# Two transformer blocks on 8 cores: key weights of heads 0 and 1 placed in a later ring slot, level decays in PSUM, values ahead of g_b, rows turned in halves

## The chip, the cores and the metric

The kernel runs on the 8 cores of one Trainium2 chip. Each core computes 64 of the 512 rows of the output and the earlier rows that those depend on; the cores exchange nothing. The metric is the device time of the slowest core in microseconds, and the median of several runs is taken. Engines are named as in the profile: PE is TensorE, DVE VectorE, ACT ScalarE, POOL GpSimd, SP the engine whose queue issues most transfers.

## The reference

```python
x = first_block(x, mem, ...)          # mLSTM, pooling and memory attention, w_out, rmsnorm
p = x @ w_in_2 + b_in_2
a_u, a_v, q, k, v, r, a_low, g_a, g_b = split(p)
y_a = gelu(a_u) * mixed(layer_norm(gelu(a_v)))            # w_s over 128 tokens
log_f = log_sigmoid(a_low @ w_gate2 + b_gate) / 16
o = gla_chunked(q, k, v, log_f)                            # gated linear attention, 4 heads
y_b = rmsnorm(o) * gla_norm_g * silu(r)
m = sigmoid(g_a) * y_a + sigmoid(g_b) * y_b
h = layer_norm(alpha * x + m @ w_out_2)
f = square(relu(h @ w_ff1_2)) @ w_ff2_2
out = layer_norm(alpha * h + f)
```

## The kernel before

Everything is float32. Some products are made of three products of a high and a low part (`three`, lines 629 to 631), so their operands are split first: ACT copies the high part, DVE subtracts it for the low one. The first block of the reference takes the first 340 us or so; the change lies in what follows and in the hand-over.

The last product of the first block, `w_out_products`, fills pairs of banks with keys ("wo", b, t). "wo", 6 is ended by the second weights of w_out from `w_hi2` and `w_lo2`, which lie at A + 40 KB to A + 56 KB; between its two tiles `turn_row(0)` transposes rows of x1, `turn_row(1)` follows it, and then comes the last product ("wo", 0). The transposes of both rows use banks 2 and 3. ACT and DVE work through lists written out by hand (`w_out_operands` on either engine). ACT's list, at this place: the high part of the key weights of heads 0 and 1 (`key_weights_hi`, line 1538), four copies of bias and gate rows, `x1_turned(0)` (line 1530), `x1_turned(1)`. DVE's list: low part of the key weights of head 0, bias rows, gate rows, three small picks, `x1_lower(0)`, which frees banks 2 and 3, two folds, `x1_lower(1)`, the low part of head 1.

The second block runs on streamed weights. Its 34 loads, numbered 0 to 33 in the order of `own_list`, go to 16 KB places of a ring (`place_of`, list `RING`), 2 MB each (the last four 1 MB); SP issues them in order, each as soon as the load before it in its place has been used (`load_own`). Loads 2 and 3 are a_u, 4 and 5 a_v, 6 and 7 g_a, 8 and 9 r, 10 and 11 g_b, 12 and 13 v2, 14 and 15 w_out2, 16 to 23 ff1, 24 to 33 ff2. The places from A + 40 KB (place 5) and from `TURNED` (places 6 and 7) hold key weights and turned x1 first: loads from 12 on (`LATE`) wait until the keys of head 3 are done, loads from 18 on (`LAST_PLACE`) until the weighted x1 is done.

PE's order in the second block stands at the end of its program: queries, a_low, keys, gate logits, a_u, a_v, keys, g_a, scores of the past and of six levels, r, weighted x1, g_b, mixer, values, w_out2, layer norm, ff1 in four parts, ff2 in four parts, layer norm. Matmuls of streamed weights have line 1052 (`rows_product`), those of the values line 1200, of a_v line 1131. A bank is taken by PE when the engine that read its last contents has freed it (`take`, `free`); `full` waits for PE, `drained` for the reader. `keep_warm` is a number of matmuls on constants.

The level decays (`level_decay`, 128 x 1536) are subtracted by DVE, put through exp by ACT and multiplied on k and q by DVE. In the gated step, ACT squares the rows o, POOL takes rstd, DVE multiplies o by rstd and R (which holds silu(r) * sigmoid(g_b)), PE turns four tiles (`turn_own`), DVE makes `m_t` in eight pieces, PE multiplies by w_out2. The residual is added by 16 matmuls (line 1073) after the first of two weight blocks. `row_stats` and the layer norm have the same form: DVE, PE, DVE, POOL, DVE, PE, DVE.

Of the kernel before, what the change touches and what calls it, by code (L numbers as in the profile page):

```python
# [99 lines left out]
def own_list():  # L100
# [13 lines left out]
    for name, c0 in (("a_u", 0), ("a_v", D), ("g_a", low0 + THIN), ("r", 4 * D), ("g_b", low0 + THIN + D), ("v2", 3 * D)):  # L114
        stream(name, "w_in_2", c0, D)
# [8 lines left out]
def two_blocks(nc, a, out, m_spill):  # L124
# [42 lines left out]
    for i in (1, 0):  # L167
# [117 lines left out]
             for h, o in enumerate((56, 64, 40, 48))]  # L285
# [9 lines left out]
    LEVEL_E = at("level_decay", [P, LEVELS, H, OWN], A + 56 * K1)  # L295
# [47 lines left out]
    with ctx:  # L343
# [53 lines left out]
        v_var, vhat_done, u_gated, o_squared, m_ready = (sem(s) for s in ("sg_v_var", "v_hat", "u_gated", "o_squared", "m_t"))  # L397
        half_var, row_var, h1_ready, h2_done = sem("half_row_mean_var"), sem("row_var"), sem("h1_t"), sem("h2_done")
# [150 lines left out]
        place_of = [9, 8, 0, 1, 3, 2, 4, 9, 0, 1, 3, 2]  # L549
        LATE = len(place_of)  # L550
        place_of += [5, 6, 4, 9, 0, 1]
        LAST_PLACE = len(place_of)
        place_of += [(7, 10, 3, 2, 5, 6, 4, 9, 0, 1)[(i - LAST_PLACE) % 10] for i in range(LAST_PLACE, len(streams))]
# [36 lines left out]
        def when_done(key, ready, k):  # L590

            return (ready, 1) if k < KC - 1 else (bank_free[turn[key][0]], 1)
# [9 lines left out]
        def each_token(c):  # L602

            return VC[:, c:c + KC].unsqueeze(2).to_broadcast([P, KC, OWN])

# [6 lines left out]
        def _(pe):  # L612
# [447 lines left out]
            def when(key, ready, x, k):  # L1060

                if k < KC - 1:
                    pe.wait_ge(ready, k + 1)
                else:
                    drained(pe, key)
                return x[:, k, :]

            def residual(dst, x):

                pe.wait_ge(alpha_set, 1)  # L1070
                for j in range(4):
                    for e in range(2):
                        pe.matmul(dst[half(e), tile_of(j)], x(4 * e + j), ALPHA_I[:, :], start=False, stop=False)
# [45 lines left out]

            def mixer_values():  # L1120
# [27 lines left out]
            def level_products():  # L1148

                pe.wait_ge(level_qk, 2)  # L1150
# [78 lines left out]
            keys(0, 1)  # L1229
            drained(pe, "q2")  # L1230
# [4 lines left out]
            keys(1, 1)  # L1235
# [8 lines left out]
            turn_own(AU, 4, 6, "u_t")  # L1244
            rows_product("g_b", 3, own_x, B_GB)
            mixer()
            gla_values()
            keep_warm(WARM_O, 2)
            for i in range(2): drained(pe, ("o", i))
            turn_own(ON, 4, 6, "o_t")  # L1250
            rows_product("w_out2", 7, lambda k: when("o_t", m_ready, MT_, k), between=lambda dst: residual(dst, lambda k: X1O[:, k, half(1)]))
            keep_warm(WARM_STATS, 2)
            row_stats(0)
            keep_warm(WARM_NORM, 2)
            drained(pe, "w_out2")
            turn_own(XN1, 4, 1, "h1_t")
# [14 lines left out]
        def _(act):  # L1271
# [260 lines left out]
            def key_weights_hi(h):  # L1532
# [3 lines left out]
                if h == 2:  # L1536
                    full(act, ("wo", 0, 1))
# [117 lines left out]
            keys(0)  # L1655
            b = full(act, "q_t")
# [12 lines left out]
            keys(1)  # L1669
# [3 lines left out]
            act.activation(LEVEL_E[:, :, :, :], LEVEL_E[:, :, :, :], ACT.Exp, scale=1 / TEMP).then_inc(level_exp, 1)  # L1673
# [27 lines left out]
            b = full(act, "g_b")  # L1701
            ins = act.activation(GB[:, :], b[:, :], ACT.Sigmoid)
            free(ins, "g_b")
            for i in range(2):
                b = full(act, ("o", i))
                act.activation(ON[:, 256 * i:256 * i + 256], b[:, 0:DV], ACT.Square, scale=1 / 16,
                               accum_out=OSQ[:, i:i + 1]).then_inc(o_squared, 1)
            for g in range(FF + 1):
# [12 lines left out]
        def _(dve):  # L1721
# [592 lines left out]
            for l in range(LEVELS):  # L2314
                n, left, right = level_halves(l)
                cum = CUM[:, :, LAST].rearrange("p h (b t) -> p h b t", t=2 * n)
                to = LEVEL_E[:, l, :, :].rearrange("p h (b t) -> p h b t", t=2 * n)
# [9 lines left out]
            dve.wait_ge(level_exp, 1)  # L2327

            for n, (to, src) in enumerate(((LEVEL_K, K2[:, :, LAST]), (LEVEL_Q, QO[:, :, :]))):
                if n: dve.wait_ge(level_qk, n)  # L2330
                dve.tensor_tensor(to[:, :, :, :], LEVEL_E[:, :, :, :], src.unsqueeze(1).to_broadcast([P, LEVELS, H, OWN]),
                                  ALU.mult).then_inc(level_qk, 1)
# [40 lines left out]
            drained(dve, "r")  # L2373
            drained(dve, "g_b")
            link(dve.tensor_tensor(R[:, :], R[:, :], GB[:, :], ALU.mult))

# [11 lines left out]

            dve.wait_ge(rstd_done, R_O)
# [4 lines left out]
            b = full(dve, "o_t")  # L2394
            drained(dve, "u_t")
            for k in range(KC):
                dve.scalar_tensor_tensor(MT_[:, k, :], turned_rows(b)[:, k // 4, k % 4, :], col(C_GN + k), YA[:, k, :],
                                         ALU.mult, ALU.add).then_inc(*when_done("o_t", m_ready, k))

            def row_stats(n, key):  # L2400
# [6 lines left out]
                free(dve.tensor_copy(STAT[:, 0:2], s[:, 0:2]), ("stats", n))  # L2407
                drained(dve, ("stats", n))
                link(dve.tensor_tensor(STAT[:, 2:3], MV[:, 0:1], STAT[:, 0:1], ALU.subtract))
                dve.scalar_tensor_tensor(STAT[:, 1:2], STAT[:, 2:3], STAT[:, 2:3], STAT[:, 1:2], ALU.mult, ALU.add).then_inc(row_var, 1)  # L2410
# [4 lines left out]
            ins = dve.tensor_scalar(XN1[:, :], b[:, :], STAT[:, 0:1], RST[:, 0:1], ALU.subtract, ALU.mult)  # L2415
            free(ins, "w_out2")
            b = full(dve, "h1_t")
# [291 lines left out]
```

## Time and profile before

| | us |
|---|---|
| three runs: median, lowest, highest | 543.56, 542.32, 544.45 |
| profiled execution, its own time | 541.26 |
| its span on the slowest core of the page | 539.1 |
| spans of the 8 cores, shortest and longest | 528.0, 539.3 |
| PE busy | 515.6 (96%) |
| DVE, ACT, POOL busy | 311.4, 227.8, 36.0 |
| HBM read | 111.98 MB |

The slices of the page show PE busy nearly everywhere. The mean busy share of the DMA engines is high from about the 25th of 40 slices on, with one low slice among them. The chain that ended last is PE for 82% and DMA for 11% of the span. The shares are those of the whole span; for the second block the same views were read from 325 us on.

### The profile page before, as it was taken

Reading aid. Unit: us, or ns where it says so; the run is one execution under the profiler, and the core shown is the slowest. Engines: PE = TensorE matmul, PEld = TensorE weight load, DVE = VectorE, ACT = ScalarE, POOL = GpSimd, SP = SyncE. Lnnn points to the kernel's source line nnn. Section 1 sums busy time; section 2 is a strip of 40 time slices with the busy share of each in tenths; the row PEclk is TensorE's granted clock in tenths of the full one; section 3 lists DMA queues with packets and bytes.
Section 4 is the critical chain, followed back from the end, with each engine's and each line's share of the span. In section 5 each row is a group of like instructions: output and inputs, shape, how many; then the busy total and the mean of one; then the engine's idle time right before and its main releaser. Section 6 shows DMA issues by size and latency. Waiting matters only on the chain.

```text
span 539.1 us, 6830 instructions; the slowest of 8 cores (528.0 to 539.3 us)
## 1 busy us (share of the span) xinstructions
PE 515.6 (96%) x2769; PEld 382.3 (71%) x2769; DVE 311.4 (58%) x443; ACT 227.8 (42%) x301; POOL 36.0 (7%) x62
## 2 busy tenths in 40 slices
PE   6799999999999999999999999999999999999964
PEld 5786888888888888888888887863766945533321
DVE  2469767787877876677899768555248222300002
ACT  3577557547744316735355346455343210011000
POOL 0033101000000010000000102100001002000000
PEclk9999999999999999999999999999999999999998
DMA  7795677570422221320286667999949999999992
GB/s 187 223 336 223 164 285 188 95 218 3 154 80 79 78 79 33 111 94 23 103 273 193 115 225 239 329 349 324 338 136 311 306 318 337 306 362 337 343 382 84
DMA packets 14271, 112.69 MB, mean 209 GB/s; under 512 B 2076, under 2 KB 2908, under 8 KB 5536
## 3 DMA queue, kind: packets, MB, share of 16 engines
q1 hardware_dynamic: 12080, 101.21, 54.4%
q0 software_dynamic: 1792, 10.76, 10.0%
q8 instruction: 22, 0.36, 0.3%
q10 hardware_dynamic: 368, 0.28, 0.2%
q14 instruction: 9, 0.07, 0.1%
HBM read 111.98 MB, written 0.27 MB: 208 GB/s over the span
## 4 chain that ended last, share of the span: by engine, by line
PE 82%; DMA 11%; DVE 3%; SPq 1%; issue 1%; ACT 1%; POOL 0%; POOLq 0%; DVEq 0%
PE bank L629 19%; PE bank L631 19%; PE bank L630 19%; PE bank L1052 12%; DMA own_w<-in_w_own 6%; DMA w_raw_vm<-in_w_blocks 3%; PE bank L1131 3%; PE bank L724 2%; DMA w_raw<-in_w_blocks 2%; PE bank L840 2%; PE bank L1200 1%; SPq L2527 1%; DVE w_lo L1732 1%; PE bank L1087 1%; PE bank L1214 1%
## 5 line engine op out<-in xcount | busy, mean ns | idle before, releaser
L629 PE MATMUL bank<-act_t_hi,w_hi 128*128 128x512 f32 x224 | 88.0, 393 | 0.0
L631 PE MATMUL bank<-act_t_hi,w_lo 128*128 128x512 f32 x224 | 87.3, 390 | 0.0
L630 PE MATMUL bank<-act_t_lo,w_hi 128*128 128x512 f32 x224 | 87.2, 389 | 0.0
L1732 DVE TENSOR_TENSOR w_lo<-w_raw,w_hi 128x2048 fp32r<-128x2048 f32 (+2 forms) x25 | 46.4, 1864 | 34.5 <-ACT w_hi L1290 23.5
L631 PEld LDWEIGHTS bank<-act_t_hi,w_lo 128*128 128x128 f32 x224 | 42.0, 188 | 8.9
L630 PEld LDWEIGHTS bank<-act_t_lo,w_hi 128*128 128x128 f32 x224 | 42.1, 188 | 8.5
L629 PEld LDWEIGHTS bank<-act_t_hi,w_hi 128*128 128x128 f32 x224 | 42.1, 188 | 8.5
L2403 DVE BATCH_NORM_STATS2 bn<-bank 128x6 f32<-128x512 f32 x2 | 1.4, 700 | 70.0 <-PE bank L1052 70.0
L1290 ACT ACTIVATE w_hi<-w_raw 128x2048 fp32r<-128x2048 f32 (+1 forms) x19 | 33.7, 1773 | 8.4 <-PE bank L631 7.0
L1052 PE MATMUL bank<-own_w,hidden_t 128*64 128x512 f32 x128 | 28.7, 596 | 4.9 <-DMA own_w<-in_w_own 4.9
L1052 PE MATMUL bank<-own_w,h_t 128*64 128x512 f32 x128 | 28.1, 594 | 0.5 <-DVE h_t L2419 0.5
L1052 PE MATMUL bank<-own_w,x_t_chunk 128*64 128x512 f32 x128 | 28.3, 595 | 0.0
L629 PE MATMUL bank<-w_hi,y_left_hi 128*128 128x512 f32 x72 | 28.2, 392 | 0.0
L631 PE MATMUL bank<-w_hi,y_left_lo 128*128 128x512 f32 x72 | 28.1, 390 | 0.0
L630 PE MATMUL bank<-w_lo,y_left_hi 128*128 128x512 f32 x72 | 28.0, 389 | 0.0
L1052 PEld LDWEIGHTS bank<-own_w,hidden_t 128*64 128x64 f32 x128 | 8.9, 137 | 23.3 <-issue 17.3
L1884 DVE SCALAR_TENSOR_TENSOR qk<-bank,vector_columns_sb,qk 128x511 f32<-128x511 f32 (+2 forms) x24 | 17.9, 748 | 8.2 <-ACT qk L1480 7.6
L1052 PEld LDWEIGHTS bank<-own_w,h_t 128*64 128x64 f32 x128 | 9.8, 137 | 16.8 <-issue 16.2
L1052 PEld LDWEIGHTS bank<-own_w,x_t_chunk 128*64 128x64 f32 x128 | 8.8, 137 | 17.0 <-issue 17.0
L1712 ACT ACTIVATE relu_rows<-bank 128x512 f32<-128x512 f32 x4 | 2.4, 598 | 42.6 <-PE bank L1052 42.6
L1501 ACT ACTIVATE y_left_hi<-y 128x1024 fp32r<-128x1024 f32 x9 | 9.4, 1053 | 22.1 <-PE bank L631 16.7
L629 PE MATMUL bank<-act_t_hi,k_w_hi 128*128 128x256 f32 x64 | 18.6, 290 | 0.0
(395 smaller groups left out, 1106.4 us busy)
## 6 DMA issues: line engine op xcount, KB each, us to landing
own_w<-in_w_own SPq DMA_DIRECT2D x30, 2048.0 KB, 19.6
w_raw<-in_w_blocks SPq DMA_DIRECT2D x19, 1024.0 KB, 5.8
w_vo_sums<-in_vo_quadrants POOLq DMA_DIRECT2D x4, 1024.0 KB, 7.9
w_out_sums<-in_wo_quadrants POOLq DMA_DIRECT2D x4, 1024.0 KB, 9.2
own_w<-in_w_own SPq DMA_DIRECT2D x4, 1024.0 KB, 35.4
w_vo_sums<-in_vo_quadrants SPq DMA_DIRECT2D x3, 1024.0 KB, 6.0
residual<-in_x SPq DMA_DIRECT2D x4, 512.0 KB, 12.2
w_out_sums<-in_wo_quadrants SPq DMA_DIRECT2D x2, 1024.0 KB, 8.8
```

Of the source, the lines that this page charges most:

```text
L629: pe.matmul(dst, lh, rh, start=start, stop=False, skip_group_check=onto)
L630: pe.matmul(dst, lh, rl, start=False, stop=False, skip_group_check=onto)
L631: return pe.matmul(dst, ll, rh, start=False, stop=stop, skip_group_check=onto)
L724: last = pe.transpose(dst[:, tile_of(i)], src(i), IDENT[:, :])
L840: last = pe.matmul(dst[:, c:c + P + 1], PP[h % 2][:, w:w + P], V[:, i, h, :], start=i == 0, stop=i == j)
L1052: last = pe.matmul(dst[half(e), :], x, w[:, kk, 512 * e:512 * e + 512], start=fresh and k == 0, stop=bool(end) and k == KC - 1)
L1087: last = pe.matmul(dst[0:6 * THIN, :], LOW_W[:, k, :], x[:, k, :], start=k == 0 and x is TH, stop=k == KC - 1 and x is TL)
L1131: last = pe.matmul(dst[i][:, :], X1O[:, k, :], w[:, kk, 512 * i:512 * i + 512], start=False, stop=k == KC - 1)
L1290: act.activation(WH[slot_of(n)][:, c0:w], raw_of(n)[:, c0:w], ACT.Copy).then_inc(w_hi, 1)
L1501: act.activation(wo_left(x)[0][:, :, :], wo_left_of(x), ACT.Copy).then_inc(x_hi, 1)
L1732: return dve.tensor_tensor(dst, src, hi.bitcast(f32), ALU.subtract)
L1884: ins = dve.scalar_tensor_tensor(QK[:, c, back:S], b[:, 0:S - back], col(C_CW + 8 * (3 - back) + c), QK[:, c, back:S], ALU.mult, ALU.add)
```

## The change

- The key weights of heads 0 and 1 lie at A + 40 KB to A + 56 KB (place 5), those of heads 2 and 3 at A + 56 KB to A + 72 KB. ACT's copy for head 0 waits for ("wo", 6, 1) in its new home; before, the copy for head 2 waited for ("wo", 0, 1).
- PE computes the second half of the keys of head 1 ahead of the gate logits instead of after a_v, and ACT copies them out ahead of the turned q. Load 8 goes to place 5 as soon as they are done; the places of the later loads are renumbered.
- The level decays lie in banks 0, 1 and 7. Their exp is three instructions, and the products with k and q are six of 512 columns instead of two of 1536.
- v2 is loaded and multiplied ahead of g_b, and the mixer stands between them. ACT squares o ahead of the sigmoid of g_b, which is cut in two; DVE multiplies o by rstd and silu(r) first, and by sigmoid(g_b) in halves afterwards.
- The turned rows ahead of w_out2 and of ff1 go through two banks in halves. The residual stands ahead of w_out2. `WARM_O` matmuls fall away.
- In the row statistics DVE reads two values from the bank, and the copy comes after them.

```diff
...
-    for name, c0 in (("a_u", 0), ("a_v", D), ("g_a", low0 + THIN), ("r", 4 * D), ("g_b", low0 + THIN + D), ("v2", 3 * D)):
+    for name, c0 in (("a_u", 0), ("a_v", D), ("g_a", low0 + THIN), ("r", 4 * D), ("v2", 3 * D), ("g_b", low0 + THIN + D)):
...
-             for h, o in enumerate((56, 64, 40, 48))]
+             for h, o in enumerate((40, 48, 56, 64))]
...
-    LEVEL_E = at("level_decay", [P, LEVELS, H, OWN], A + 56 * K1)
...
+        gb_sigmoid, on_ready = sem("gate_b_half_sigmoid"), sem("o_gated_half")
+        ln1_rows = sem("ln1_rows_first_half")
...
-        place_of = [9, 8, 0, 1, 3, 2, 4, 9, 0, 1, 3, 2]
+        place_of = [9, 8, 0, 1, 3, 2, 4, 9]
+        EARLY_KEYS = len(place_of)
+        place_of += [5, 0, 1, 3, 2]
...
-        place_of += [5, 6, 4, 9, 0, 1]
+        place_of += [6, 4, 9, 5, 0]
...
-        place_of += [(7, 10, 3, 2, 5, 6, 4, 9, 0, 1)[(i - LAST_PLACE) % 10] for i in range(LAST_PLACE, len(streams))]
+        place_of += [(7, 10, 1, 3, 2, 6, 4, 9, 5, 0)[(i - LAST_PLACE) % 10] for i in range(LAST_PLACE, len(streams))]
...
         def loads_of(i):
...
         def when_done(key, ready, k):
...
-            return (ready, 1) if k < KC - 1 else (bank_free[turn[key][0]], 1)
+            return (bank_free[turn[key, k // 2 % 2][0]], 1) if k in (5, 7) else (ready, 1)
...
+        def half_turned(b, k):
...
+            return b[:, 0:256].rearrange("p (j e t) -> p e j t", e=2, t=OWN)[:, k // 4, k % 2, :]
...
         def turned_rows(b):
...
         def each_token(c):
...
+        def level_decay(i):
...
+            return bank[(0, 1, 7)[i]][:, :].rearrange("p (l h t) -> p l h t", l=2, h=H)
...
         def level_halves(l):
...
             def when(key, ready, x, k):
...
-                if k < KC - 1:
-                    pe.wait_ge(ready, k + 1)
+                if k in (5, 7):
+                    drained(pe, (key, k // 2 % 2))
...
-                    drained(pe, key)
+                    pe.wait_ge(ready, min(k + 1, 6))
...
-            def residual(dst, x):
+            def residual(dst, x, begin=False):
...
-                        pe.matmul(dst[half(e), tile_of(j)], x(4 * e + j), ALPHA_I[:, :], start=False, stop=False)
+                        pe.matmul(dst[half(e), tile_of(j)], x(4 * e + j), ALPHA_I[:, :], start=begin and j == 0, stop=False)
...
             def own_x(k):
...
+            def turn_half(src, i, b, key):
...
+                dst = take(b, (key, i))
+                for j in range(2):
+                    last = pe.transpose(dst[:, tile_of(j)], src[:, tile_of(2 * i + j)], IDENT[:, :])
+                give(last, (key, i))
...
             def mixer_values():
...
             def level_products():
...
-                pe.wait_ge(level_qk, 2)
+                pe.wait_ge(level_qk, LEVELS)
...
+            keys(1, 1)
...
             mixer_values()
-            keys(1, 1)
...
             rows_product("g_a", 6, own_x, B_GA)
...
+            gla_values()
+            mixer()
             rows_product("g_b", 3, own_x, B_GB)
-            mixer()
-            gla_values()
-            keep_warm(WARM_O, 2)
-            for i in range(2): drained(pe, ("o", i))
-            turn_own(ON, 4, 6, "o_t")
-            rows_product("w_out2", 7, lambda k: when("o_t", m_ready, MT_, k), between=lambda dst: residual(dst, lambda k: X1O[:, k, half(1)]))
+            w_out2 = take(7, "w_out2")
+            residual(w_out2, lambda k: X1O[:, k, half(1)], begin=True)
+            for i in range(2):
+                pe.wait_ge(on_ready, i + 1)
+                turn_half(ON, i, (6, 5)[i], "o_t")
+            rows_product("w_out2", 7, lambda k: when("o_t", m_ready, MT_, k), onto=w_out2, end="w_out2")
...
+            pe.wait_ge(ln1_rows, 1)
+            turn_half(XN1, 0, 1, "h1_t")
...
-            turn_own(XN1, 4, 1, "h1_t")
+            turn_half(XN1, 1, 5, "h1_t")
...
                 if h == 0:
...
-                if h == 2:
-                    full(act, ("wo", 0, 1))
+                    full(act, ("wo", 6, 1))
...
             def w_out_first_lefts():
...
+            keys(1)
...
-            keys(1)
...
-            act.activation(LEVEL_E[:, :, :, :], LEVEL_E[:, :, :, :], ACT.Exp, scale=1 / TEMP).then_inc(level_exp, 1)
+            for i in range(LEVELS // 2):
+                act.activation(level_decay(i), level_decay(i), ACT.Exp, scale=1 / TEMP).then_inc(level_exp, 1)
...
-            b = full(act, "g_b")
-            ins = act.activation(GB[:, :], b[:, :], ACT.Sigmoid)
-            free(ins, "g_b")
...
+            b = full(act, "g_b")
+            act.activation(GB[:, 0:DV], b[:, 0:DV], ACT.Sigmoid).then_inc(gb_sigmoid, 1)
+            free(act.activation(GB[:, DV:], b[:, DV:], ACT.Sigmoid), "g_b")
...
-                to = LEVEL_E[:, l, :, :].rearrange("p h (b t) -> p h b t", t=2 * n)
+                to = level_decay(l // 2)[:, l % 2, :, :].rearrange("p h (b t) -> p h b t", t=2 * n)
...
-            dve.wait_ge(level_exp, 1)
...
-            for n, (to, src) in enumerate(((LEVEL_K, K2[:, :, LAST]), (LEVEL_Q, QO[:, :, :]))):
-                if n: dve.wait_ge(level_qk, n)
-                dve.tensor_tensor(to[:, :, :, :], LEVEL_E[:, :, :, :], src.unsqueeze(1).to_broadcast([P, LEVELS, H, OWN]),
-                                  ALU.mult).then_inc(level_qk, 1)
+            for to, src in ((LEVEL_K, K2[:, :, LAST]), (LEVEL_Q, QO[:, :, :])):
+                for i in range(LEVELS // 2):
+                    dve.wait_ge(level_exp, i + 1)
+                    dve.tensor_tensor(to[:, 2 * i:2 * i + 2, :, :], level_decay(i), src.unsqueeze(1).to_broadcast([P, 2, H, OWN]),
+                                      ALU.mult).then_inc(level_qk, 1)
...
-            drained(dve, "r")
-            drained(dve, "g_b")
-            link(dve.tensor_tensor(R[:, :], R[:, :], GB[:, :], ALU.mult))
...
+            drained(dve, "r")
...
-            b = full(dve, "o_t")
+            for i in range(2): drained(dve, ("o", i))
+            for i in range(2):
+                c = slice(256 * i, 256 * i + 256)
+                if i == 0:
+                    dve.wait_ge(gb_sigmoid, 1)
+                else:
+                    drained(dve, "g_b")
+                dve.tensor_tensor(ON[:, c], ON[:, c], GB[:, c], ALU.mult).then_inc(on_ready, 1)
...
-                dve.scalar_tensor_tensor(MT_[:, k, :], turned_rows(b)[:, k // 4, k % 4, :], col(C_GN + k), YA[:, k, :],
+                b = full(dve, ("o_t", k // 2 % 2))
+                dve.scalar_tensor_tensor(MT_[:, k, :], half_turned(b, k), col(C_GN + k), YA[:, k, :],
...
             def row_stats(n, key):
...
-                free(dve.tensor_copy(STAT[:, 0:2], s[:, 0:2]), ("stats", n))
+                link(dve.tensor_tensor(STAT[:, 2:3], MV[:, 0:1], s[:, 0:1], ALU.subtract))
+                dve.scalar_tensor_tensor(STAT[:, 1:2], STAT[:, 2:3], STAT[:, 2:3], s[:, 1:2], ALU.mult, ALU.add).then_inc(row_var, 1)
+                free(dve.tensor_copy(STAT[:, 0:1], s[:, 0:1]), ("stats", n))
...
-                link(dve.tensor_tensor(STAT[:, 2:3], MV[:, 0:1], STAT[:, 0:1], ALU.subtract))
-                dve.scalar_tensor_tensor(STAT[:, 1:2], STAT[:, 2:3], STAT[:, 2:3], STAT[:, 1:2], ALU.mult, ALU.add).then_inc(row_var, 1)
...
-            ins = dve.tensor_scalar(XN1[:, :], b[:, :], STAT[:, 0:1], RST[:, 0:1], ALU.subtract, ALU.mult)
+            for i in range(2):
+                c = slice(256 * i, 256 * i + 256)
+                ins = dve.tensor_scalar(XN1[:, c], b[:, c], STAT[:, 0:1], RST[:, 0:1], ALU.subtract, ALU.mult)
+                if i == 0: ins.then_inc(ln1_rows, 1)
...
-            b = full(dve, "h1_t")
...
-                dve.tensor_scalar(H1T[:, k, :], turned_rows(b)[:, k // 4, k % 4, :], col(C_L1G + k), col(C_L1B + k),
+                b = full(dve, ("h1_t", k // 2 % 2))
+                dve.tensor_scalar(H1T[:, k, :], half_turned(b, k), col(C_L1G + k), col(C_L1B + k),
...
-            drained(pool, "o_t")
+            drained(pool, ("o_t", 1))
...
-            for i in range(7, LATE): load_own(i)
+            for i in range(7, EARLY_KEYS): load_own(i)
+            full(sp, ("k2", 1))
+            for i in range(EARLY_KEYS, LATE): load_own(i)
...
```

## Rows read from the trace of the kernel before

**Rows 1.** Spans and clocks of the cores, the two longest.
```profile
core 4: 539.1 us, clock 0.996
core 6: 539.3 us, clock 0.992
```
**Rows 2.** Core 6, chain of waits, from 325 us: start us, us, what.
```profile
383.23 0.12 PE bank L630
...
450.42 2.43 PE bank L1214 x20
...
457.79 0.87 PE bank L1073 x16
...
496.46 33.85 DMA own_w<-in_w_own
530.35 1.96 PE bank L1052 x8
```
**Rows 3.** Core 6, TensorE in order: start us, us, line, what [idle before, releaser].
```profile
10.23 0.36 PE L629 MATMUL bank<-mem_t_hi,w_hi 128*128 128x256 f32 x1 [3.21 <-DVE mem_t_lo L2256]
...
334.31 1.16 PE L724 MATMUL bank<-ident,residual 128*128 128x128 f32 x8 [0.52 <-DVE act_t_lo L1732]
...
418.82 0.35 PE L629 MATMUL bank<-scores_t_hi,x_hi 128*128 128x256 f32 x1 [0.27 <-issue]
...
454.13 3.65 PE L1052 MATMUL bank<-own_w,m_t 128*64 128x512 f32 x16 [0.47 <-DVE m_t L2397]
...
467.26 13.95 PE L1052 MATMUL bank<-own_w,h_t 128*64 128x512 f32 x64 [0.53 <-DVE h_t L2419]
...
505.47 7.04 PE L1052 MATMUL bank<-own_w,hidden_t 128*64 128x512 f32 x32
```
**Rows 4.** Core 6, waits of TensorE: us in total, times, longest.
```profile
PE bank L1052 <- DMA own_w<-in_w_own: 5.2, 4, 2.2
```
**Rows 5.** Core 6, three windows; at the end clock, DMA share, GB/s.
```profile
10.00:20.00 10.00, 8.47 (x48) 8.14 (x48) 4.84 (x8) 4.51 (x8) 0.00 (x0) 0.66 0.99 247
380.00:400.00 20.00, 20.00 (x140) 16.58 (x140) 5.91 (x16) 8.47 (x9) 0.74 (x2) 1.00 0.54 194
480.00:500.00 20.00, 20.00 (x97) 6.91 (x95) 0.00 (x0) 3.53 (x6) 0.00 (x0) 1.00 1.01 336
```
**Rows 6.** Core 6, DMA issues of the sync queue in order.
```profile
333.83 0.33 SPq L2522 DMA_DIRECT2D own_w<-in_w_own  x1
...
397.18 0.80 SPq L2522 DMA_DIRECT2D own_w<-in_w_own  x2
```
**Rows 7.** Those issued at 397.18, median us to landing: first alone, both.
```profile
own_w<-in_w_own SPq DMA_DIRECT2D x1, 2048.0 KB, 10.8
...
own_w<-in_w_own SPq DMA_DIRECT2D x2, 2048.0 KB, 14.4
```
**Rows 8.** Core 6, ScalarE in order.
```profile
325.29 2.00 ACT L1538 ACTIVATE k_w_hi<-own_w 128x1024 fp32r<-128x1024 f32 x2
...
328.48 0.63 ACT L1581 ACTIVATE bias_rows_hi_lo<-bias_rows_raw 32x512 fp32r<-32x512 f32 x1
...
330.63 1.09 ACT L1530 ACTIVATE act_t_hi<-bank 128x512 fp32r<-128x512 f32 x2 [0.21 <-PE bank L724]
...
381.94 0.60 ACT L1666 ACTIVATE v_hat<-bank 128x512 f32<-128x512 f32 x1 [10.16 <-PE bank L1131]
```
**Rows 9.** Core 6, VectorE in order.
```profile
329.74 1.22 DVE L1732 TENSOR_TENSOR k_w_lo<-own_w,k_w_hi 128x1024 fp32r<-128x1024 f32 x1
330.99 0.68 DVE L1732 TENSOR_TENSOR bias_rows_hi_lo<-bias_rows_raw,bias_rows_hi 16x512 fp32r<-16x512 f32 x1
...
333.49 1.27 DVE L1732 TENSOR_TENSOR act_t_lo<-bank,act_t_hi 128x512 fp32r<-128x512 f32 x2
...
402.16 1.76 DVE L2331 TENSOR_TENSOR level_q<-level_decay,q_own_t 128x1536 f32<-128x1536 f32 x1
...
408.91 1.53 DVE L2351 TENSOR_TENSOR level_scores<-bank,level_masks 64x512 f32<-64x512 f32 x2 [0.86 <-PE bank L1157]
```

## The prediction

> **What bounds the kernel now.** I read the cores first: 4 and 6 end last, with hardly any low clock [rows 1]. All numbers below are core 6's. The chain of waits ends in a transfer: the last load of the ring is issued at 496.46, lands 33.85 later at 530.3, and 8 matmuls of 1.96 us follow [rows 2]. So the reader should look at the stream of loads, not at PE's share. PE starts the second quarter of ff2 at 505.47 and three quarters of 7.04 us are left: without waits it would end at 526.6 [rows 3], while it does end at 532.3. The wait view books 5.2 us of that as waiting for streamed weights [rows 4]. The stream itself runs at 336 GB/s with the DMA engines full in a late window, 6.2 us for 2 MB, but at 194 GB/s and a share of 0.54 in 380 to 400 [rows 5]: it is dry there, because loads 12 and 13 may only be issued at 397.18, when the keys are done [rows 6]. The first of the two lands 10.8 us after that; the two have a median of 14.4, so the second needs 18.0 and lands at 415.6 [rows 7]. The end is therefore set by two things that lie within 6 us: the stream after its dry stretch, and PE's own sum.
>
> **The free place: what it brings.** After the change loads 8 to 12 are issued ahead of the dry stretch (five instead of four), so that load 13 is the first to be issued after the keys of head 3. With PE unchanged it lands 10.8 us after 397.15, at 407.9, instead of at 415.6 [rows 6, 7]: the whole stream behind it comes 7.7 us earlier. The waits of the later loads in their new places come at the same points of PE's program or are covered by three and more loads in flight, so I cost the renumbering at nothing; a place that came free late would cost what the stream then stands still. By the stream alone the end falls from 532.3 to 524.6.
>
> **The new wait on ("wo", 6, 1): what it costs.** This is the part that I weigh most. ACT copies the high key weights of heads 0 and 1 at 325.29 [rows 8]. The bank for which it must now wait is full at 333.8: SP issues a load on the same condition at 333.83 [rows 6]. Queued behind it on ACT are four copies of bias and gate rows and `x1_turned(0)`; queued behind the low part of head 0 on DVE are bias, gate rows, picks and `x1_lower(0)`, which alone frees banks 2 and 3 for PE's `turn_row(1)`. PE already waits 0.52 us for it, until 334.31 [rows 3]. The new times: ACT's high part of head 0 ends at 334.9 and that of head 1 at 335.9 (2.00 for both [rows 8]); the two bias copies, at 0.65 each (328.48 is the second, 330.4 the end of the fourth, [rows 8]), end at 337.2, the gate rows at 338.5 and the first turned half at 339.1. DVE makes the low part of head 0 from 334.95 (1.22), then waits for the bias rows and starts their low part at 337.2 instead of 330.99, a shift of 6.2; the rest of its list to `x1_lower(0)` took 2.5 us (330.99 to 333.49 [rows 9]) and takes it again. So `turn_row(1)` starts at 340.5 instead of 334.31, and everything of PE behind it is 6.2 us late. Nothing hides this: PE takes its work in order, and the last product of w_out stands behind the turn. Bounds: 5.5 if the picks overlap better, 6.7 if ACT's copies are spaced wider.
>
> PE then stands still for 6.7 us, twice as long as anywhere in this trace. In the start of core 6 a gap of 3.21 us [rows 3] was followed by a window with a mean granted clock of 0.66 of full [rows 5]: at the two levels of 1.2 and 2.4 GHz that is 6.8 us at the lower one. I expect the drop here too. Some of the low stretch falls into the gap itself; the part on the 5.4 us product behind it costs half its length. From nothing (no drop) to 3.4 us (all 6.8 on work); I take 1.9, as the larger part of a 6.8 us stretch, 3.8, on work. The page "TensorE: Matmul & The Clock Gate" of the Trainium skill (section "HAM oscillation — how this bites in real kernels") says that gaps of PE make the array fall back to the low clock and that the next burst starts cold; by it the delay is 8.1, without it 6.2.
>
> **Keys of head 1 moved ahead.** 24 matmuls at 0.12 us [rows 2], 2.9 us in all, leave the place behind a_v, where they hid the freeing of bank 4 by ACT: `v_hat` runs from 381.94 for 0.60 [rows 8], and PE went straight on with another bank. The keys of head 2 need that bank at once, so PE waits about 0.35 us (nothing to 0.6). The gate chain starts 2.9 us later; its results, the decays, are wanted only after the keys of head 3, and both engines on it idle for some 10 us in between (ACT 10.16 ahead of `v_hat` [rows 8]). ACT's copy ahead of q_t runs as late as the keys do, 0.6 us, and half of it was waited for before: nothing more than 0.3.
>
> **Level decays in PSUM.** DVE writing a bank is in no row. The twelve subtractions lie in a stretch in which DVE is idle. The products: 2 x 1.76 become 6, and 128 x 512 from a bank takes 0.69 elsewhere, 0.6 apart: 3.5 to 3.9 [rows 9]. Two things cover them: they end at 403.9, and DVE, after the work that follows them, still idles 0.86 us ahead of the level masks at 408.91 [rows 9]. Cost zero; beyond about 0.5 us each further one would fall on the weighted x1, where PE already waits 0.27 [rows 3].
>
> **Values ahead of g_b, halves, statistics.** Before, PE stands at `keep_warm` and two short waits from 450.42 to 454.13 [rows 2, 3] while ACT, POOL, DVE and PE pass o along. After, that chain lies under the mixer and g_b (10.3 us of PE). What is left behind g_b: half a sigmoid 0.4, half a product 0.45, two turns 0.45, one piece of `m_t` 0.4, together 1.75 us, in the first half of which the residual (0.87 us [rows 2]) is done that stood inside w_out2. PE's saving: 3.7 + 0.87 - 1.8 = 2.7 us. The layer norm ahead of ff1 loses one step of 0.19 and half of the rows' 0.8, of which `keep_warm` gives back some: 0.6 us. PE's own sum falls by 3.3, to 523.3. Its price if the cover of g_b were gone would be the same 2.7. The statistics at the end save 0.2, and that is on the path.
>
> **The sum.** PE is later by 6.2 + 1.9 + 0.35 = 8.45 at the point that releases load 13. The stream ends at 530.3 - 7.7 + 8.45 = 531.05, and the last 8 matmuls (1.96) end at 533.0. PE's own sum is 523.3 + 8.45 = 531.75, so the stream is still what ends last, by 1.2. That is 0.7 later than 532.3; less 0.2 at the tail, 0.5 us slower. The profiled execution took 541.26, 2 us more than its span; the median of the runs is 543.56, so the same step gives 544.1. About 0.5% (2.7 us) is what a measurement of this kernel can tell from no change.
>
> **Rivals.**
> 1. The wait on ACT does not reach PE (another order of release than I read): PE is not late, load 13 gives its full 7.7, PE's sum ends at 523.3 and the stream at 524.6. Change -7.7 - 0.2 + 0.35 = -7.6: 536.0. For it: the whole rest of the change is a saving. Against it: four rows of three engines that chain without a gap. Chance 0.10.
> 2. The wait bites but the clock holds, as it did on most cores at shorter gaps: PE late by 6.55, change -1.4: 542.2. Chance 0.12.
> 3. The other side: the level decays in banks. If DVE or ACT takes about 0.7 us more for each of the six products, 4 us, all beyond 0.5 lands on level masks, scores and weighted x1. PE's own sum becomes 531.75 + 3.5 = 535.2 and is then the bound, 2.3 above the forecast, with 0.5 to 1 for the later release of load 18: 547.0. It decides from 0.1 us per product on. Against it: products read from a bank take no longer in this trace. Chance 0.12.
> 4. The forecast, 0.66, with its own range of 542 to 546.
>
> **How the numbers follow.** Predicted is the forecast, 544.1. The bounds of its costs (clock 0 to 3.4, stall 5.5 to 6.7, bank 0 to 0.6) and the spread of the runs give 541 to 546.5; with rival 3 the range is 540.9 to 547.2, and rival 1 is left out. Faster by over 0.5% means under 540.8: rival 1 and a little of rival 2, 0.13. Slower by over 0.5% means above 546.3: rival 3 and the upper tail of the forecast, 0.21. Within: 0.66.
>
> **What would show it.** ACT idle for 8 us ahead of the high key weights with PE as releaser; a gap of 6 to 7 us on PE ahead of the second `turn_row`, released by `act_t_lo`; a lower clock in the slice around 340 us; load 13 landing about where it did before although it is the first after the keys; g_b ending some 1.8 us ahead of w_out2; PE waiting for streamed weights in ff2 by about as much less as PE is late. It would be wrong if the gap is under 3 us, if the stream is dry at another place, or if the matmuls of the weighted x1 start later than the stall explains.

## The result, and the profile after

Over 22 runs of each kernel the changed one has a median of 545.67 us and the one before 544.54 us; runs that were disturbed are left out of the ratio, which is 1.003 (95% interval 1.0017 to 1.0044). In a second comparison (16 runs of the kernel before) it is 1.0046 (1.0027 to 1.0064). The change makes the kernel slower by 0.3 to 0.5%, 1.6 to 2.5 us, where the prediction said 0.5 us. That is at the edge of what such a measurement can tell from no change.

The profiled execution took 547.70 us, 2 us above the median. The cores of the changed kernel that end last, in the form of [rows 1]:

```profile
core 0: 545.9 us, clock 0.982
core 4: 545.8 us, clock 0.985
```

I read core 4. One thing has to be known first: its last product ahead of the stall ends at 337.35, 3.55 us later than the 333.80 of core 6 before. I don't count that as the change's doing: up to there both run the same instructions, and the changed kernel's other execution, e0 below, is at this place at 333.27. So 3.55 is taken off where the two are compared. e0 needs no such care.

TensorE in order (start us, us, engine and line, what, [idle before it, releaser]), core 4 of the changed kernel; the rows answer to [rows 3]:

```profile
333.55 1.04 PE L735 MATMUL bank<-ident,residual 128*128 128x128 f32 x8
...
344.12 1.94 PE L735 MATMUL bank<-ident,residual 128*128 128x128 f32 x8 [6.77 <-DVE act_t_lo L1754]
345.72 0.78 PE L640 MATMUL bank<-w_hi,y_left_hi 128*128 128x512 f32 x1
346.29 0.63 PE L641 MATMUL bank<-w_lo,y_left_hi 128*128 128x512 f32 x1
...
348.38 0.39 PE L640 MATMUL bank<-w_hi,y_left_hi 128*128 128x512 f32 x1
...
397.26 0.36 PE L640 MATMUL bank<-act_t_hi,k_w_hi 128*128 128x256 f32 x1
...
430.68 0.35 PE L640 MATMUL bank<-scores_t_hi,x_hi 128*128 128x256 f32 x1 [0.28 <-issue]
...
444.21 3.67 PE L1218 MATMUL bank<-own_w,score_weighted_x_t 128*64 128x256 f32 x32 [0.44 <-ACT score_sums L1721]
...
462.62 1.04 PE L1084 MATMUL bank<-alpha_ident,x_t_chunk 128*64 128x128 f32 x16
463.83 0.77 PE L1135 MATMUL bank<-ident,o_gated_rows 128*128 128x128 f32 x4 [0.17 <-DVE o_gated_rows L2419]
464.81 7.09 PE L1063 MATMUL bank<-own_w,m_t 128*64 128x512 f32 x32 [0.21 <-DVE m_t L2423]
```

The second `turn_row` stands 6.77 us behind its predecessor's work instead of 0.52, and the matmuls behind it take 0.63 instead of 0.39 until 348.4. Between the weighted x1 and w_out2 there are three short waits (0.44, 0.17, 0.21) where `keep_warm` and the longer stand were.

What PE waits for comes from the two engines that the prediction walked through. ScalarE and VectorE of the same core, in order; they answer to [rows 8, 9]:

```profile
337.47 2.00 ACT L1559 ACTIVATE k_w_hi<-own_w 128x1024 fp32r<-128x1024 f32 x2 [8.54 <-PE bank L642]
339.50 0.63 ACT L1601 ACTIVATE bias_rows_hi<-bias_rows_raw 16x512 fp32r<-16x512 f32 x1
...
341.99 1.06 ACT L1552 ACTIVATE act_t_hi<-bank 128x512 fp32r<-128x512 f32 x2
```

```profile
338.56 1.23 DVE L1754 TENSOR_TENSOR k_w_lo<-own_w,k_w_hi 128x1024 fp32r<-128x1024 f32 x1 [5.18 <-ACT k_w_hi L1559]
340.81 0.68 DVE L1754 TENSOR_TENSOR bias_rows_hi_lo<-bias_rows_raw,bias_rows_hi 16x512 fp32r<-16x512 f32 x1 [1.03 <-ACT bias_rows_hi_lo L1602]
...
343.30 1.27 DVE L1754 TENSOR_TENSOR act_t_lo<-bank,act_t_hi 128x512 fp32r<-128x512 f32 x2
...
412.24 1.88 DVE L2352 TENSOR_TENSOR level_k<-bank,k 128x512 f32<-128x512 f32 x3
414.04 1.88 DVE L2352 TENSOR_TENSOR level_q<-bank,q_own_t 128x512 f32<-128x512 f32 x3
...
420.77 1.53 DVE L2372 TENSOR_TENSOR level_scores<-bank,level_masks 64x512 f32<-64x512 f32 x2 [0.73 <-PE bank L1175]
```

ScalarE sits idle for 8.54 us in front of the high key weights until PE has finished the product in its bank; the first half of VectorE's `act_t_lo`, the low part that frees the banks for the second turn, is ready at 343.9. It starts 9.8 us behind the 333.49 of before, 3.55 of them from this core's later start. The six level products, now with one operand in a bank, take 3.7 us in all against 3.5 before, and VectorE still waits ahead of the masks, 0.73 instead of 0.86 [rows 9].

Waits of TensorE (us in total, times, longest), core 4; the first stood at 0.5 before, the second at 5.2 [rows 4], the third is new:

```profile
PE bank L735 <- DVE act_t_lo L1754: 6.8, 1, 6.8
...
PE bank L1063 <- DMA own_w<-in_w_own: 2.9, 3, 2.0
...
PE bank L1218 <- ACT score_sums L1721: 0.4, 1, 0.4
```

And the stretches of the same core (busy us of PE, its weight loads, VectorE, ScalarE, GpSimd; then granted clock, DMA share, GB/s), to be held against [rows 5]:

```profile
337.00:344.00 7.00, 0.35 (x2) 0.00 (x0) 4.32 (x9) 5.48 (x8) 0.00 (x0) 0.82 1.01 433
344.00:349.00 5.00, 4.88 (x17) 4.29 (x18) 4.29 (x6) 1.20 (x2) 0.00 (x0) 0.57 0.69 292
...
437.00:445.00 8.00, 7.56 (x66) 6.96 (x66) 1.09 (x2) 0.97 (x2) 0.00 (x0) 1.00 0.96 223
```

The clock fell inside the gap and stayed low behind it: 0.18 of 7 us and 0.43 of 5 us, both times two, are 6.8 us at 1.2 GHz. The third row is a stretch in which the stream runs at two thirds of the 336 GB/s of [rows 5]; it comes back below.

### The profile page after: what moved, and what is told of

Read it like the earlier page. It is cut to its first block, busy times and chain, and to the rows that moved or that the text cites. A ratio compares the mean times of both kernels' runs of the same rounds, so it can differ in the third digit from the quotient of the medians.

```text
span 545.9 us, 6803 instructions; the slowest of 8 cores (532.9 to 545.9 us)
## 1 busy us (share of the span) xinstructions
PE 517.2 (95%) x2749; PEld 384.4 (70%) x2749; DVE 312.0 (57%) x449; ACT 228.5 (42%) x304; POOL 35.8 (7%) x62
## 3 DMA queue, kind: packets, MB, share of 16 engines
q0 software_dynamic: 1792, 10.76, 10.2%
## 4 chain that ended last, share of the span: by engine, by line
PE 83%; DMA 11%; DVE 2%; SPq 2%; ACT 1%; issue 1%; POOLq 0%; POOL 0%; DVEq 0%; ACTq 0%
PE bank L640 19%; PE bank L642 19%; PE bank L641 19%; PE bank L1063 12%; DMA own_w<-in_w_own 6%; DMA w_raw_vm<-in_w_blocks 3%; PE bank L1149 3%; PE bank L735 2%; DMA w_raw<-in_w_blocks 2%; PE bank L851 2%; PE bank L1218 1%; SPq L2556 1%; DVE w_lo L1754 1%; PE bank L1098 1%; PE bank L1120 1%; PE bank L1232 1%
```

## The experiments

The kernels were timed in three groups, each beside the kernel before on the same chip (medians of before 541.99, 541.31 and 543.81 us), so ratios are compared and not microseconds of different groups.

**The wait alone (e1).** The kernel before, with nothing but the new wait:

```diff
                 if h == 0:
                     act.wait_ge(own_loaded[place_of[0]], 16)
+                    full(act, ("wo", 6, 1))
```

> The kernel before, with one line added: ScalarE's high key weights of head 0 wait for ("wo", 6, 1). Theory (the wait costs PE 6.2 us of stall and about 1.9 us of low clock, and the stream of loads hangs on the keys that come 8.1 us later): 7.5 to 8.5 us slower than before, a ratio of 1.014 to 1.016, a gap of 6.7 us on PE ahead of the second turn_row, load 12 issued 8 us later. Rival (the wait is hidden and the change lost its gain elsewhere): within 1 us of before.

Measured: median 549.18, ratio 1.0118 (1.007 to 1.0166), 6 to 7 us slower and so less than the 7.5 to 8.5 expected, though the interval reaches over both. The wait view of its slowest core names the same releaser with the same time, and TensorE in order shows the same slow turn:

```profile
PE bank L724 <- DVE act_t_lo L1733: 6.8, 1, 6.8
```

```profile
342.52 1.94 PE L724 MATMUL bank<-ident,residual 128*128 128x128 f32 x8 [6.77 <-DVE act_t_lo L1733]
344.12 0.78 PE L629 MATMUL bank<-w_hi,y_left_hi 128*128 128x512 f32 x1
344.69 0.63 PE L630 MATMUL bank<-w_lo,y_left_hi 128*128 128x512 f32 x1
```

One line is enough for the whole stall and the whole low stretch. It costs a little less at the end than at its place: from the keys' load to the last landing this execution needs 130.9 us against 133.1 before (the table below).

**The key split behind what PE waits for (e2).** The changed kernel, with the copies of heads 0 and 1 moved behind `x1_turned(0)` on ScalarE and the low part of head 0 behind the two last folds on VectorE. The wait is still there, but the copies that PE's turn needs no longer stand behind it:

```diff
                 act.wait_ge(vo_lo, wo_count(M4))
-                key_weights_hi(0)
-                key_weights_hi(1)
...
                 x1_turned(0)
+                key_weights_hi(0)
+                key_weights_hi(1)
                 x1_turned(1)
...
-                key_weights_lo(0)
...
                 wo_last_fold(6, 1)
+                key_weights_lo(0)
                 x1_lower(1)
```

> The changed kernel, with the high key weights of heads 0 and 1 behind x1_turned(0) in ScalarE's list and the low part of head 0 behind the folds of ("wo", 6) in VectorE's list; nothing else. Theory (the wait costs because of what is queued behind it): the gap on PE ahead of the second turn_row falls from 6.8 to under 0.6 us, the clock stays up there, load 13 is issued about 8 us earlier, and the kernel is 6 to 8 us faster than before (ratio 0.985 to 0.989). Rival (the early place brings little, or the level decays in banks cost): the gap goes, but the time stays within 2 us of before.

Measured: 534.36, ratio 0.9857 (0.9828 to 0.9886). TensorE of core 5 in order, and ScalarE of the same core, where the wait has shrunk to 2.18 us:

```profile
334.25 1.04 PE L735 MATMUL bank<-ident,residual 128*128 128x128 f32 x8
```

```profile
334.51 2.01 ACT L1559 ACTIVATE k_w_hi<-own_w 128x1024 fp32r<-128x1024 f32 x2 [2.18 <-PE bank L642]
```

The turn has no idle time ahead of it, and the clock of all cores is 0.992 and more. With the stall gone the rest of the change is worth 7 to 8 us. The wait for streamed weights is down to 1.0 us:

```profile
PE bank L1063 <- DMA own_w<-in_w_own: 1.0, 2, 0.5
```

**The same without the early place (e3).** e2 with the ring order of before, one load fewer ahead of the keys of head 3:

```diff
-        place_of += [5, 0, 1, 3, 2]
+        place_of += [0, 1, 3, 2]
         LATE = len(place_of)
-        place_of += [6, 4, 9, 5, 0]
+        place_of += [5, 6, 4, 9, 0, 1]
...
```

> The kernel e2_late_key_split, with the order of places of the kernel before: no load goes to place 5 until the keys of head 3 are done, so four loads instead of five are issued ahead of the dry stretch. Theory (the stream sets the end, and a load more ahead of the dry stretch is what the change brings): back to the time of before, within 1 us, with PE waiting 7 to 9 us for streamed weights in ff2 although it comes to ff1 some 3 us earlier. Rival (PE's own sum sets the end, and its shorter chains bring the gain): 3 us faster than before, as fast as e2 or nearly.

Measured: 541.41, ratio 0.9992 (0.9964 to 1.002). Everything that e2 won is gone, 7.0 us in the same group. So without the early place nothing of the gain is left, as the prediction's account of the stream had it; how much the place brings by itself, e5 shows below. But PE waits for the stream for less than the 7 to 9 us that I expected, 5.0 us on the slowest core and 2.6 to 7.7 on the others:

```profile
PE bank L1063 <- DMA own_w<-in_w_own: 5.0, 4, 2.5
```

**The gap filled (e4).** The changed kernel with 26 small matmuls of ones into bank 4, which is free there, inside the gap; the wait stays. This parts the stall from the low clock:

```diff
+                pe.wait_ge(bank_free[4], uses[4])
+                for _ in range(26):
+                    pe.matmul(bank[4][:, 0:P], ONES[:, :], ONES[:, :], start=True, stop=True)
                 turn_row("x1T", x1_done, 1)
```

> The changed kernel, with 26 matmuls on constants into bank 4 ahead of the second turn_row, which fill the gap of 6.8 us. Theory (part of the delay is the low clock after the gap): the granted clock stays at full level there, turn_row takes 1.0 instead of 1.9 us, and the kernel is 1.5 to 2.5 us faster than the changed one, a ratio to before of 0.999 to 1.000. Rival (the low stretch costs nothing that reaches the end): as the changed kernel, 1.003.

Measured: 541.92, ratio 0.9996 (0.9975 to 1.0018). TensorE of core 5:

```profile
339.98 1.16 PE L735 MATMUL bank<-ident,residual 128*128 128x128 f32 x8 [0.98 <-DVE act_t_lo L1757]
```

The turn still starts at 340, but takes 1.16 and not 1.94 us. Against the changed kernel's 1.003 and 1.0046 the clock is worth 0.34 to 0.5%, 1.8 to 2.7 us, though these ratios are of different groups.

**The changed kernel again (e0).**

> The changed kernel once more, beside the others of this call on the same chip. Theory and rival alike: a ratio of 1.000 to 1.006 to before; it is here so that the next three are read against it.

Measured: 543.66, ratio 1.0046 (1.0027 to 1.0064). Its slowest core, 3, is the cleanest execution to hold against core 6 before. TensorE, the first load behind the keys of head 3, and the end of the chain of waits:

```profile
340.04 1.94 PE L735 MATMUL bank<-ident,residual 128*128 128x128 f32 x8 [6.77 <-DVE act_t_lo L1754]
```

```profile
405.28 0.33 SPq L2551 DMA_DIRECT2D own_w<-in_w_own  x1
```

```profile
501.90 30.35 DMA own_w<-in_w_own
532.30 1.96 PE bank L1063 x8
```

The load that the keys of head 3 release is issued 8.10 us later than the 397.18 of [rows 6]; the last 8 matmuls start 1.95 us later than the 530.35 of [rows 2].

**The ring part alone (e5).** The kernel before with the early keys, the new ring order, the level decays in banks and the late split of e2; values, g_b and the halves stay as before. The place of the two calls is the diff's core:

```diff
             keys(0, 1)
+            keys(1, 1)
...
             mixer_values()
-            keys(1, 1)
```

> The kernel before with the ring part of the change alone (key weights of heads 0 and 1 in place 5, keys of head 1 early, load 8 early, level decays in banks), and the key weights split late as in e2_late_key_split. Left out are values ahead of g_b, the halves, the residual ahead and the statistics. Theory (two bounds lie close: with the stream 7.7 us earlier PE's own sum, 526.6 on core 6 of before, ends last): 4.5 to 6 us faster than before, a ratio of 0.989 to 0.992, and 1.5 to 3 us slower than e2; PE waits under 1.5 us for streamed weights in ff2. Rival (the stream alone sets the end): as fast as e2, 0.986.

Measured: 535.79, ratio 0.9907 (0.9883 to 0.9931). The chain of waits of its slowest core ends in matmuls with no transfer among them, and no row of its wait view has a streamed weight:

```profile
504.31 1.02 PE bank L1078 x16
505.34 20.62 PE bank L1057 x96
525.99 0.71 DVE bn L2407
```

With the early place and PE's chains of before, PE alone is the bound. **The rest alone (e7)** is the kernel before with the other half of the change: values ahead of g_b, the rows turned in halves, the residual ahead of w_out2, the shorter statistics.

```diff
-    ... ("g_a", low0 + THIN), ("r", 4 * D), ("g_b", low0 + THIN + D), ("v2", 3 * D)):
+    ... ("g_a", low0 + THIN), ("r", 4 * D), ("v2", 3 * D), ("g_b", low0 + THIN + D)):
```

> The kernel before with the other part of the change alone: values ahead of g_b in loads and in PE's program, rows turned in halves, the residual ahead of w_out2, the statistics. Places and key weights as before. Theory (PE comes to ff1 about 2.7 us earlier and waits for the stream instead, which ends when it did): 0 to 0.7 us faster than before, a ratio of 0.9985 to 1.000, and 2 to 3 us more waiting for streamed weights in ff2. Rival (PE's own sum sets the end): 2.5 to 3.5 us faster, 0.994.

Measured: 540.22, ratio 0.999 (0.9977 to 1.0002): nothing that can be told from no change. PE saves its time (from the keys' load to ff1 67.41 us against 70.08 before), and stands waiting for the stream instead: 5.4 us on the slowest core against 5.2 on before's, and 4.9 against 3.7 on the mean of the eight cores, less than the 2 to 3 more that I expected. TensorE of core 0:

```profile
513.87 3.65 PE L1058 MATMUL bank<-own_w,hidden_t 128*64 128x512 f32 x16 [3.02 <-DMA own_w<-in_w_own]
518.80 7.10 PE L1058 MATMUL bank<-own_w,hidden_t 128*64 128x512 f32 x32 [1.28 <-DMA own_w<-in_w_own]
```

Together with the early place it does count: e2, which has both parts, stands at 0.9857 and (e8) 0.9867, e5 at 0.9907, in part in different groups. That is 0.4 to 0.5%, 2.2 to 2.7 us, about what PE saves there; the intervals of the three just touch.

**The mixer ahead of the values (e6, e9).** The new wait of 0.44 us for `score_sums` suggested a swap in e2:

```diff
-            gla_values()
             mixer()
+            gla_values()
```

> The kernel e2_late_key_split with the mixer ahead of the values, so that ScalarE's copy of the score sums lies under the mixer. In the trace of the changed kernel PE waits 0.44 us for that copy. Theory: the wait goes, and POOL's rstd of o still lies under g_b; PE's own sum falls by 0.4, and the time by 0 to 0.4 us against e2. Rival (the squares and rstd now end behind g_b): 0.5 to 1 us slower than e2.

Measured: 536.76, ratio 0.9907 (0.9872 to 0.9942). The wait for `score_sums` is gone, and a longer one has come. The wait view of TensorE, and the row of VectorE that stands behind it, both of core 3:

```profile
PE bank L1202 <- issue: 2.0, 1, 2.0
```

```profile
433.04 0.69 DVE L2391 TENSOR_TENSOR w_s_t<-w_s_t,causal_to_own 128x512 f32<-128x512 f32 x1 [1.81 <-DMA b_s_all<-in_b_s_own]
```

The mixer's first matmuls (line 1202) need the masked `w_s_t`. The step that masks it starts only when `b_s_all` has landed and ends at 433.73, and PE goes on at 433.84, so I read the wait that the view books as "issue" as one for this step; with the mixer moved to the front it lies on PE's path. The theory missed this wait, and the rival named another cause. Both kernels were run once more in the third group:

> The kernel e2_late_key_split again, as the measure for the mixer's place on the same chip: a ratio of 0.984 to 0.989 to before.

> The kernel e6_mixer_first again, since its ratio in one call can't be held against that of e2 in another. Theory (only the wait of 0.44 us for the copy of the sums is taken away): within 0.5 us of e8. Rival (the values behind the mixer put squares and rstd behind g_b): 1 us and more slower than e8, with a longer gap on PE ahead of w_out2.

Measured: e2's kernel 538.02, ratio 0.9867 (0.9849 to 0.9885); e6's kernel 537.74, ratio 0.9887 (0.9863 to 0.991). The intervals overlap; the swap brings nothing that the runs show, and the second execution of e6's kernel has the same wait of 2.0 us. The kernel of e2 is faster than both the one before and the changed one, by 1.3 to 1.4% against the one before.

## Why the prediction held, and where its terms were off

Two distances tell the sum's terms apart: A, from the start of the second turn to the load released by the keys of head 3 (PE's work, the same instructions in the same number), and B, from there to the landing of the last load (the stream).

| execution, core | turn starts | load issued | A | last load lands | B |
|---|---|---|---|---|---|
| before, 6 | 334.31 | 397.18 | 62.87 | 530.31 | 133.1 |
| wait alone (e1), 0 | 342.52 | 407.75 | 65.23 | 538.62 | 130.9 |
| changed, 4 | 344.12 | 409.04 | 64.92 | 537.03 | 128.0 |
| changed again (e0), 3 | 340.04 | 405.28 | 65.24 | 532.25 | 127.0 |
| gap filled (e4), 5 | 339.98 | 403.00 | 63.02 | 530.14 | 127.1 |
| late split (e2), 5 | 334.25 | 397.44 | 63.19 | 523.60 | 126.2 |
| late split, old places (e3), 4 | 335.37 | 398.54 | 63.17 | 530.56 | 132.0 |
| rest alone (e7), 0 | 335.33 | 398.20 | 62.87 | 528.86 | 130.7 |

**The new wait.** Predicted: PE still for 6.7 us, 6.2 us late. Measured: a gap of 6.77; the turn starts 344.12 - 334.31 = 9.81 later, less 3.55 is 6.26, and in e0, whose last product ends at 333.27, 340.04 - 334.31 + 0.53 = 6.26 too. The chain over ScalarE, its bias and gate rows and VectorE is the one foretold, step by step in the rows above. e1 shows that this wait is the cause, e2 that PE stands still for nothing once the steps it needs no longer queue behind it. Rival 1, that the wait doesn't reach PE, falls.

**The clock.** Predicted 1.9 (0 to 3.4). In the table A is 62.9 to 63.2 where the clock held and 64.9 to 65.2 where it fell: 2.0 to 2.4 us. Over all eight cores it is 62.86 before, 63.0 in e4, and 64.5 to 65.8 in the two executions of the changed kernel, so 1.6 to 2.9 us. e4, whose gap is as wide but filled, has the A of the kernels without a gap. So rival 2, the clock that holds, falls; e4 makes its case by hand, and its ratio's interval (1.4 us faster to 1.0 slower) ends where rival 2 stood. The page "TensorE: Matmul & The Clock Gate" of the Trainium skill (section "HAM oscillation — how this bites in real kernels") says that a burst behind a long wait begins at the low clock; this trace agrees, with 1.94 us for a turn that otherwise takes 1.04.

**Bank 4 behind a_v.** Predicted 0.35. The first matmul of the keys at 397.26 starts with no idle time ahead of it, and A of e2 is at most 0.3 above before's, with all its small differences: the term is about 0. With it PE's delay at the key point was to be 8.45; it is 6.26 + 2.0 = 8.3 in core 4, and 409.04 - 397.18 - 3.55 gives the same 8.3.

**The stream.** This is the step that failed in its size: "the whole stream behind it comes 7.7 us earlier". Load 13 does land where it should, at 418.94 - 3.55 = 415.4 against the 415.6 that follow from [rows 6, 7], with PE 8.3 later. But B, 130.7 to 133.1 with the old places, is 126.2 to 128.0 with the new ones, and for the changed kernel 5.1 to 6.1 less than in the execution that I read. Over all cores of the eight executions of the table whose chain ends in a transfer (62 of 64) B has a mean of 131.1 with the old places (128.1 to 133.7) and of 126.6 with the new ones (124.7 to 129.4), 4.5 less.

Most of the error lies in the 7.7 itself. It is the distance between the landings of two loads that are in flight together. What the change takes out of the stream behind the keys is one load, 2 MB, and the prediction's own row prices 2 MB of the full stream at 6.2 us. Over the whole of B, core 6 before and core 4 after (columns as above):

```profile
397.18:530.31 133.13, 126.33 (x773) 64.10 (x773) 31.66 (x49) 21.42 (x32) 5.54 (x11) 1.00 0.97 324
409.04:537.03 127.99, 123.98 (x753) 62.24 (x753) 31.89 (x55) 21.58 (x35) 5.54 (x11) 1.00 0.95 320
```

One load less at 324 GB/s is 6.5 us, and the rest at 320 instead of 324 gives back 1.6: that is the 5.1 of core 4 within 0.2. In the first 100 us behind the keys' load both kernels move the same 32.08 MB, 321 GB/s.

Why core 4's stream runs at the lower mean is not settled, and no run was made on it. In both kernels the stream is slow while GpSimd's loads of `w_s_t` and `b_s_all` are under way, and slower after the change. The dip in core 6 before, in the same columns:

```profile
427.00:433.00 6.00, 6.00 (x47) 4.95 (x48) 0.69 (x1) 2.06 (x3) 0.00 (x0) 1.00 0.98 261
```

At 261 instead of 336 GB/s 6 us lose 1.3; the 8 us at 223 of the changed core 4 lose 2.7. But ahead of its dip the changed stream had moved more than the one before, so the dip is not shown to be the cause.

**PE's own sum.** Predicted 3.3 less. From the keys' load to ff1 core 6 before needs 467.26 - 397.18 = 70.08 [rows 3, 6], core 4 after 476.45 - 409.04 = 67.41: 2.67 less. The wait of 0.44 for `score_sums`, which I did not have, makes up most of the difference: ScalarE copies the sums of the scores at 443.37, and PE, done with the turn of u at 443.8, comes to the values at once; before, g_b stood between and hid the copy. What is left behind g_b was sized well: from the residual's start to w_out2 it is 464.81 - 462.62 = 2.2 us against 1.75 in the prediction.

**Level decays in PSUM.** Predicted nothing, with 3.5 to 3.9 us for the six products. Measured 3.7, and the cover has shrunk from 0.86 to 0.73. Weighted x1 waits 0.28 as before (0.27). Rival 3 falls.

**The sum.** For e0 against the execution of before: 8.10 later at the keys' load, 133.1 - 127.0 = 6.1 earlier in the stream, 0.3 saved at the tail (from the last matmuls' end to the end of its time 8.65 us, against 8.95), that is 1.7, and its 542.91 stand 1.65 above 541.26. This execution was 0.53 ahead of the one before already at the stall, so the change itself delays the keys' load by 8.63 and costs 2.2. The prediction had 8.45 - 7.7 - 0.2 = 0.5; with 6.2 for the one load its sum gives 2.0, inside the measured 1.6 to 2.5. The stall, the clock and the path were as foretold, and on the cores read here so was what ends last, the stream, with PE's wait for it down from 5.2 to 2.9 and 1.7. That margin is thin: on core 5 of e0 the wait view has no row for streamed weights, and the last load lands 0.05 us ahead of its matmuls. The net was off by 1.1 to 2 us since it is a small difference of two large terms, one of which was 1.5 us or more too large. That it stayed inside the range (2.7 us faster to 3.6 slower) is owed to the width of the range.

## What to carry to other kernels

A wait that is put into an engine's list costs what is queued behind it, not what it guards: move the guarded step behind the instructions that another engine waits for, before judging the idea that needed the wait. Here the same change is 0.3 to 0.5% slower or 1.3 to 1.4% faster by the place of three calls. Where a stream and the matrix engine end within a few microseconds of each other, a saving on the one that ends first shows as nothing (e7), and a saving on the other counts until the first takes over (e5: 5.0 us where both savings together bring 7.7). And a load taken out of a full stream is worth its bytes at the rate of the stream, here 6.2 us, not the distance between two landings.

## What the runs showed that I had not expected

After the 6.8 us gap six cores stay at the low clock for 6.8 us and two, 1 and 6, for 10.2 us, in the same execution; in core 4 the stretch goes on for 4.3 us after PE is busy again. A shorter gap does it too: in the first block of the same core PE waits 2.33 us ahead of a turn at 44.83, and the window from 45 to 50 us has a granted clock of 0.71, which is 2.9 us at the low level. 26 matmuls of ones in the long gap were enough to hold the clock: from 337 to 345 us it is 1.00 on core 5 of e4.

The dip of the stream, near 430 us before and near 440 after, has a DMA share of 0.96 to 0.98 and yet 223 or 261 GB/s: a share near one is no sign that the stream runs at its 336 GB/s. And one of the executions of the late split's repetition (e8, core 3) waits 3.9 us for the stream where the first had 1.0, with the same kernel; 3.6 of them stand ahead of the last 48 matmuls of ff2. A difference of this size between two executions need not come from the kernel.
